# A streaming-encoder block with expert retrieval: two query quarters keep their memory, a row ring of five and then nine buffers, early local products, a shared last norm

## What was changed

The ring has five buffers up to slot 55 and nine from slot 56 on; four of the nine lie in the memory of the output weights, free once the second chunk's mixing product (`y` 2) is done. What the first quarter of the query matrix stands in is no longer part of the ring, so that the quarter is loaded once and used by units 0 and 5; unit 6 and unit 7 load theirs into the places where units 5 and 6 loaded before. Local memory is laid out anew, and the subkeys share it, their last part loaded behind `q_ps` 3. The first eight experts of the first head are found from an 8 x 8 table of sums, ahead of the full top 16. The window projection of the second chunk and a first eighth of `forgets(4)` stand ahead of where they stood, and so do `normed_rows(0)` and slot 0 on ScalarE. At the end the residual x is added by TensorE within the accumulating bank, ScalarE squares the bank itself, VectorE multiplies it with the norm's weights meanwhile, and the two engines share the last scaling. There are four diagonal buffers in place of six.

```diff
-RING = 7
-DIAGS = 6
+RING = 5
+DIAGS = 4
+WIDE = 56
+BUFFER = [s % RING for s in range(WIDE)]
+BUFFER += [[5, 6, 7, 8, 1, 2, 3, 4, 0][(s - WIDE) % 9] for s in range(WIDE, PH * TOPK)]
+LANDED = [16 * BUFFER[:s + 1].count(BUFFER[s]) for s in range(PH * TOPK)]
...
-        rings = [m[:, n * 2 * D:(n + 1) * 2 * D] for m, n in ((wq_a_mem, 0), (wq_a_mem, 1), (pool_mem, 0), (pool_mem, 1), (pool_mem, 2), (pool_mem, 3))]
+        rings = [m[:, n * 2 * D:(n + 1) * 2 * D] for m, n in ((pool_mem, 0), (pool_mem, 1), (pool_mem, 2), (pool_mem, 3))]
         rings.append(pool_mem[:, 3 * chunk:3 * chunk + 2 * D])
+        rings += [wout[:, 2 * n:2 * n + 2, :].rearrange("p c n -> p (c n)") for n in range(4)]
...
-        wq_of = [wq_a, wq_b, wq_c, w_gate, w_gate, wzi[:, 0], wzi[:, 1], w_gate]
+        wq_of = [wq_a, wq_b, wq_c, w_gate, w_gate, wq_a, wzi[:, 0], wzi[:, 1]]
...
             sp.wait_ge(S["z"], BLOCKS)
-            queries_in(5)
+            queries_in(6)
...
             sp.wait_ge(S["i"], BLOCKS)
-            queries_in(6)
-            sp.wait_ge(S["q_ps"], 5)
             queries_in(7)
...
             def gather(s):
 
-                if s >= RING:
+                if s >= WIDE + 4:
+                    pool.wait_ge(S["vd"], s - 9 + 1)
+                elif s >= WIDE:
+                    pool.wait_ge(S["y"], 2)
+                elif s >= RING:
                     pool.wait_ge(S["vd"], s - RING + 1)
                 elif s == 0:
-                    pool.wait_ge(S["q_ps"], 1)
+                    pool.wait_ge(S["part"], 2)
                 elif s == 2:
-                    pool.wait_ge(S["part"], 2)
-                elif s == 4:
                     pool.wait_ge(S["swkv"], 2)
...
+            def second_chunk_finish():
+
+                dve.wait_ge(S["xsq"], 4)
+                v.tensor_tensor(xs[1], bank(B_ACC[1]), gf, ALU.mult)
...
+                v.tensor_scalar(xs[1][:, 0:HW // 2], xs[1][:, 0:HW // 2], root, None, ALU.mult).then_inc(S["fin"], 1)
...
+                first_of = cand8.rearrange("p m n -> p (m n)")
+                s.step(v.tensor_tensor(cand8, v12[:, 0, 0:8].unsqueeze(2).broadcast_to([P, 8, 8]),
+                                       v12[:, 1, 0:8].unsqueeze(1).broadcast_to([P, 8, 8]), ALU.add))
+                s.step(v.max(best[:, 0:8], first_of))
...
+                locate(0, 0, 8, 5)
...
+            def last_squares():
+                act.wait_ge(S["vd"], NHK)
+                f(st_flat, bank(B_ACC[1]), ACT.Square, accum_out=sumsq[:, 3:4]).then_inc(S["xsq"], 1)
...
+            def x_joined():
+                for half in range(2):
+                    mm(bank(B_ACC[1])[half * T:(half + 1) * T], ident[:, half * T:(half + 1) * T], xs[1], start=False, stop=False)
...
             peer_queries(0)
             peer_turned(0)
             peer_scores(0)
+            window_projected(1)
             peer_queries(1)
             normed_rows(0)
             peer_turned(1)
+            forgets(4, 0, 1)
             peer_scores(1)
             peer_queries(2)
-            window_projected(1)
             slot(0)
             peer_turned(2)
-            forgets(4, 0, 2)
+            forgets(4, 1, 2)
```

More of the change, by code:

```diff
@@ L165, in build @@
         ez, rz, ff, acc, ffo, kk, vp, kd = (gates_mem[:, n * HW:(n + 1) * HW] for n in range(DC))
[L166 to L169, removed]
+        keys_early = 3 * 4 * NKEYS
+        local_mem = sb("local_mem", [P, keys_early + DC * HW])
+        skT = local_mem[:, 0:4 * 4 * NKEYS].rearrange("p (n k) -> p n k", k=NKEYS)
+        own_mem = local_mem[:, 4 * 4 * NKEYS:]
+        kdo, vo = (own_mem[:, n * HW:(n + 1) * HW] for n in range(2))
+        qT, kT, qb, attn = (own_mem[:, 2 * HW + n * HG * T:2 * HW + (n + 1) * HG * T].rearrange("p (h t) -> p h t", h=HG) for n in range(4))
+        swq, kvn_mem = (own_mem[:, 4 * HW + n * 2 * P:4 * HW + (n + 1) * 2 * P] for n in range(2))
         kvn = kvn_mem.rearrange("p (n d) -> p n d", n=2)
-        dec, pick = (local_mem[:, D + 5 * HW + n * (LEVELS + 1) * T:D + 5 * HW + (n + 1) * (LEVELS + 1) * T].rearrange("p (n t) -> p n t", t=T) for n in range(2))
+        dec, pick = (own_mem[:, 5 * HW + n * (LEVELS + 1) * T:5 * HW + (n + 1) * (LEVELS + 1) * T].rearrange("p (n t) -> p n t", t=T) for n in range(2))
         ke = pick[:, 0:LEVELS]
@@ L183, in build @@
         mix_hg = qn[:].rearrange("p n (k t) -> p (n k) t", t=T)
-        skT = sb("skT", [P, 2 * PH, NKEYS])
-        h2_a = local_mem[:, 0:D]
+        h2_a = sb("h2", [P, D])
         diag = sb("diag", [P, DIAGS, T])
         cand = sb("cand", [P, TOPK, TOPK])
+        cand8 = diag[:, DIAGS - 1].rearrange("p (m n) -> p m n", m=8)
         rest = sb("rest", [P, 2, TOPK * TOPK])
@@ L207, in build @@
         w_q, w_gate, w_swq, w_swkv = streamed(0, HW), streamed(2 * chunk, HW), streamed(chunk, HW), streamed(3 * chunk, KV)
-        rings = [m[:, n * 2 * D:(n + 1) * 2 * D] for m, n in ((wq_a_mem, 0), (wq_a_mem, 1), (pool_mem, 0), (pool_mem, 1), (pool_mem, 2), (pool_mem, 3))]
+        rings = [m[:, n * 2 * D:(n + 1) * 2 * D] for m, n in ((pool_mem, 0), (pool_mem, 1), (pool_mem, 2), (pool_mem, 3))]
         rings.append(pool_mem[:, 3 * chunk:3 * chunk + 2 * D])
+        rings += [wout[:, 2 * n:2 * n + 2, :].rearrange("p c n -> p (c n)") for n in range(4)]
         u, vr = [r[:, 0:D] for r in rings], [r[:, D:2 * D] for r in rings]
         wq_a = wq_a_mem[:].rearrange("p (c n) -> p c n", c=DC)
-        wq_b, wq_c = (m[:, 0:DC * HW].rearrange("p (c n) -> p c n", c=DC) for m in (gates_mem, local_mem))
-        wq_of = [wq_a, wq_b, wq_c, w_gate, w_gate, wzi[:, 0], wzi[:, 1], w_gate]
+        wq_b, wq_c = (m.rearrange("p (c n) -> p c n", c=DC) for m in (gates_mem[:], local_mem[:, keys_early:]))
+        wq_of = [wq_a, wq_b, wq_c, w_gate, w_gate, wq_a, wzi[:, 0], wzi[:, 1]]
         natural = [wout[:, k, :] for k in range(BLOCKS)]
@@ L219, in build @@
         xs = [xs_a[:], rz]
-        h2 = [h2_a, x2[:, 0].rearrange("p c t -> p (c t)")]
+        h2 = [h2_a[:], x2[:, 0].rearrange("p c t -> p (c t)")]
         gf = ez
@@ L240, in build @@
         wq_in = [sem(f"wq_in{n}") for n in range(PH)]
-        uv_in = [sem(f"uv_in{n}") for n in range(RING)]
+        uv_in = [sem(f"uv_in{n}") for n in range(9)]
         v_in = [sem(f"v_in{n}") for n in range(2)]
@@ L245, in build @@
                                  "O osq oms ors on ON mixhg y x1 xsq xpr xms xrs xroot XT hT q_ps qn qT_ps qnT s_ps ss_sb "
-                                 "H2 h2 sx gx rows gates dot diag vd xf fin").split()}
+                                 "H2 h2 sx gx rows gates dot diag vd xf fin fin_b").split()}
         act_steps, dve_steps = sem("act_steps"), sem("dve_steps")
@@ L306, in _ @@
             load(iota[:], a["c_iota"], L["iota_in"])
-            load(skT[:], a["subkeysT"], L["sk_in"])
+            load(skT[:, 0:12], a["subkeysT"][:, 0:12], L["sk_in"])
             sp.wait_ge(S["ss"], BLOCKS)
             load(wout[:], a["w_out"], L["wout_in"])
-            queries_in(2, 0, 2)
+            queries_in(2, 0, 1)
             sp.wait_ge(S["i"], 3)
@@ L322, in _ @@
             sp.wait_ge(S["kdv"], 1)
-            queries_in(2, 2, DC)
+            queries_in(2, 1, DC)
             sp.wait_ge(S["part"], 2)
@@ L327, in _ @@
             load(st[:], a["alibi"][1], L["alibi_in"])
+            sp.wait_ge(S["q_ps"], 3)
+            load(skT[:, 12:16], a["subkeysT"][:, 12:16], L["sk3_in"])
             sp.wait_ge(S["i"], 5)
@@ L338, in _ @@
             sp.wait_ge(S["i"], BLOCKS)
-            queries_in(6)
-            sp.wait_ge(S["q_ps"], 5)
             queries_in(7)
[L342 to L345, removed]
+            sp.wait_ge(S["fin"], 1)
+            for half in range(2):
+                sp.dma_start(a["out"][0:T, half * HW:(half + 1) * HW], xs[0][half * T:(half + 1) * T, :]).then_inc(L["out_sem"], 16)
+            sp.wait_ge(S["fin"], 2)
+            sp.wait_ge(S["fin_b"], 1)
+            sp.dma_start(a["out"][T:, 0:HW], xs[1][0:T, :]).then_inc(L["out_sem"], 16)
             sp.wait_ge(L["out_sem"], 64)
@@ L548, in inverse_norm @@
                 dve.sem_inc(S["xms"], 1)
-                if k in (0, 3):
-                    dve.wait_ge(S["xrs"], k // 3 + 1)
+                if k == 0:
+                    dve.wait_ge(S["xrs"], 1)
                     inverse_root(nc, s, root, mean, tmp)
@@ L564, in grown_state, with first_chunk_x, first_chunk_finish @@
                 done.then_inc(S["state"], 1)
[L566 to L574, removed]
+            def first_chunk_x():
+                dve.wait_ge(S["vd"], NHK // 2)
+                v.tensor_tensor(xs[0], xs[0], bank(B_ACC[0]), ALU.add).then_inc(S["xf"], 1)
+            def first_chunk_finish():
+                inverse_norm(2, B_ACC[0])
+                dve.wait_ge(L["gf_in"], 16)
+                v.scalar_tensor_tensor(xs[0], xs[0], xstat[:, 1, 2:3], gf, ALU.mult, ALU.mult).then_inc(S["fin"], 1)
+            def second_chunk_finish():
+                dve.wait_ge(S["xsq"], 4)
```

(93 more changed lines are left out.)

14 lines of the change are left out of this document (6 added, 8 removed).

## The computation

```python
for l in range(DEPTH):
    h = _rmsnorm(x, norm1_g[l])
    proj = h @ w_in[l]
    hg_out = _hgrn2_group(...)          # gated linear recurrence over chunks of 64
    sw_out = _swa_group(...)            # sliding-window attention, own and previous chunk
    x = x + jnp.concatenate([hg_out, sw_out], axis=-1) @ w_out[l]
    x = x + _peer(_rmsnorm(x, norm2_g[l]), peer_wq[l], peer_subkeys[l], peer_u[l], peer_v[l])
return _rmsnorm(x, final_norm_g)

def _peer(h, wq, subkeys, u, v):        # 8 heads, 128 x 128 product keys, 16 experts a head
    q = (ht @ wq).reshape(T, PEER_HEADS, PEER_DKEY)
    s1 = jnp.einsum('thd,hnd->thn', q[..., :PEER_HALF], subkeys[:, 0])
    s2 = jnp.einsum('thd,hnd->thn', q[..., PEER_HALF:], subkeys[:, 1])
    v1, i1 = lax.top_k(s1, PEER_TOPK)
    v2, i2 = lax.top_k(s2, PEER_TOPK)
    cand = (v1[..., :, None] + v2[..., None, :]).reshape(T, PEER_HEADS, PEER_TOPK * PEER_TOPK)
    sc, ci = lax.top_k(cand, PEER_TOPK)
    ...
        act = jax.nn.gelu(jnp.einsum('td,thkd->thk', xb, u[ib]).astype(jnp.float32), approximate=False)
        a = (act * gb).astype(xb.dtype)
        return jnp.einsum('thk,thkd->td', a, v[ib])
```

## The kernel as it stood

| | |
|---|---|
| median of 3 runs | 584.83 us (584.72 to 586.01) |
| the profiled execution's own time | 584.34 us |
| span of its slowest core | 582.5 us (cores 574.7 to 582.5) |
| TensorE, VectorE, ScalarE, GpSimd busy | 448.8, 345.2, 223.2, 151.4 us |
| gathers: bytes, share of 16 DMA engines | 134.23 MB, 68.0% |
| other loads: bytes, share | 42.72 MB, 21.9% |
| chain that ended last, by engine | DMA 38%, PE 32%, DVE 14%, ACT 10%, issue 3% |

### One profiled run, no edit

How to read it: one execution, slowest core, us unless ns; L and a number is a source line. 1 busy time by engine, 2 the same in 40 slices (tenths; PEclk the granted TensorE clock), 3 DMA queues, 4 the chain that set the end, 5 groups by cost and what they waited for, 6 DMA issues and landing times.

```text
span 582.5 us, 5613 instructions; the slowest of 8 cores (574.7 to 582.5 us)
## 1 busy us (share of the span) xinstructions
PE 448.8 (77%) x1798; PEld 166.5 (29%) x1798; DVE 345.2 (59%) x829; ACT 223.2 (38%) x589; POOL 151.4 (26%) x139
## 2 busy tenths in 40 slices
PE   3979999999797989988898793856746675566674
PEld 1433545446532334332324240310211130001111
DVE  0184267447649569877884587377456547644344
ACT  0224533113335654556565142533232422422223
POOL 0100111010422234333334142333343333323320
PEclk9988999999999899998899796755695586555568
DMA  8999991346799899999999999999999999999993
GB/s 235 317 321 315 309 348 66 126 163 236 269 324 332 268 321 337 331 336 326 328 342 352 336 340 328 326 349 339 338 337 339 328 345 340 345 339 331 335 348 130
DMA packets 26956, 177.29 MB, mean 304 GB/s; under 512 B 3952, under 2 KB 3952, under 8 KB 9136
## 3 DMA queue, kind: packets, MB, share of 16 engines
q0 software_dynamic: 18720, 134.23, 68.0%
q1 hardware_dynamic: 8208, 42.72, 21.9%
HBM read 176.41 MB, written 0.52 MB: 304 GB/s over the span
## 4 chain that ended last, share of the span: by engine, by line
DMA 38%; PE 32%; DVE 14%; ACT 10%; issue 3%; SPq 1%; POOL 0%; DVEq 0%; ACTq 0%; POOLq 0%
DMA pool<-peer_uv,rows 32%; PE ps L1533 9%; PE ps L1253 5%; PE ps L1493 4%; PE ps L1266 4%; DVE pool L687 4%; DMA lb<-hg_lb_logits 3%; DMA xblk<-xT 3%; PE ps L1465 2%; ACT diag L1057 1%; SPq L253 1%; ACT L1051 1%; ACT L1060 1%; ACT wts L1054 1%; PE ps L1280 1%
## 5 line engine op out<-in xcount | busy, mean ns | idle before, releaser
L1533 PE MATMUL ps<-pool,diag 128*64 128x512 f32 x360 | 128.3, 799 | 64.8 <-ACT diag L1057 64.6
L366 POOL DMA_INDIRECT pool<-peer_uv,rows x90 | 96.7, 1075 | 178.0 <-PE ps L1533 168.7
L1051 ACT ACTIVATE dots<-dots 128x1 f32<-128x1 f32 x128 | 25.8, 201 | 181.1 <-DVE pool L687 123.6
L687 DVE SCALAR_TENSOR_TENSOR pool<-pool,xblk 128x1024 f32<-128x1024 f32 x45 | 55.1, 1225 | 63.6 <-DMA pool<-peer_uv,rows 63.6
L1533 PE MATMUL ps<-wq_a,diag 128*64 128x512 f32 x152 | 56.5, 835 | 39.5 <-ACT diag L1057 39.3
L1253 PE MATMUL ps<-wzi,xblk 128*128 128x512 f32 x128 | 66.4, 661 | 11.5 <-DMA wzi<-w_z 10.1
L1533 PEld LDWEIGHTS ps<-pool,diag 128*64 128x64 f32 x360 | 22.7, 164 | 153.3 <-ACT diag L1057 139.9
L687 DVE SCALAR_TENSOR_TENSOR pool<-pool,local_mem 128x1024 f32<-128x1024 f32 x45 | 54.7, 1224 | 18.2 <-DMA pool<-peer_uv,rows 17.3
L366 POOL DMA_INDIRECT wq_a<-peer_uv,rows x35 | 39.7, 1133 | 96.9 <-PE ps L1533 83.8
L1266 PE MATMUL ps<-wzi,xblk 128*128 128x512 f32 x128 | 61.7, 618 | 0.0
L1057 ACT ACTIVATE diag<-tables,wts 128x64 f32<-128x64 f32 x128 | 44.5, 348 | 4.2
(11 more groups left out here) (251 smaller groups left out, 555.9 us busy)
## 6 DMA issues: line engine op xcount, KB each, us to landing
xblk<-xT SPq DMA_DIRECT2D x8, 512.0 KB, 7.9
wout<-x SPq DMA_DIRECT2D x8, 512.0 KB, 29.3
wout<-w_out SPq DMA_DIRECT2D x1, 4096.0 KB, 21.7
pool<-w_query SPq DMA_DIRECT2D x2, 2048.0 KB, 10.9
wzi<-w_query SPq DMA_DIRECT2D x2, 2048.0 KB, 15.0
wzi<-w_z SPq DMA_DIRECT2D x4, 512.0 KB, 9.9
wzi<-w_i SPq DMA_DIRECT2D x4, 512.0 KB, 15.3
pool<-w_q SPq DMA_DIRECT2D x1, 2048.0 KB, 26.4
```

The source lines that it names most:

```text
L366: pool.indirect_dma_start(rings[s % RING], None, a["peer_uv"], bass.IndirectOffsetOnAxis(ap=at, axis=0)).then_inc(uv_in[s % RING], 16)
L687: v.scalar_tensor_tensor(u[n % RING], u[n % RING], 1.0, h2[g], ALU.mult, ALU.mult, accum_out=dots[:, n:n + 1]).then_inc(S["dot"], 1)
L1051: s.step(f(dots[:, n:n + 1], dots[:, n:n + 1], ACT.Gelu))
L1533: done = mm(bank(B_ACC[g])[half * T:(half + 1) * T], diag[:, n % DIAGS], vr[n % RING][:, half * HW:(half + 1) * HW], start=(m == 0), stop= ...
```

## Measured

The edit saved 0.79% of the run time.

The changed kernel took 581.97 us (median of 10 runs, 580.11 to 598.57) against 585.96 us (10 runs, 584.72 to 588.19). The ratio to the kernel before is 0.9921, with a 95% interval of 0.9903 to 0.9939: 4.6 us less (0.0079 x 586), 3.6 to 5.7. In some executions the cores of one die or both showed a lower granted clock (0.73 to 0.81 against 0.82 to 0.86) and took longer, which is the 598.57 here; the last two experiments were hit most, and of them only the cores at the usual clock are compared.

The account below looks back on a forecast made before the run. Bytes on the DMA engines, 99% busy from 370 to 570 us, were taken to set the end; -6.2 - 2 + 5 - 1 = -4.2 us gave 580.6 us, 8 times in 10 between 574.5 and 587.5.

Parts of the forecast that it names:

- 2 MB load left out: Query quarter load at 343 us removed: 2.1 MB at 339 GB/s, 6.2 us less of the bound resource.
- early start: Gather 1, started at 145.8 us, freed some 2.5 us earlier by the 8 x 8 table, slot 0 following: 2 us less.
- ring of five up to slot 55: Gathers can't run ahead and stalls before 337 us go uncovered: two gathers less what the next load fills, 5 us more.
- end: After the last product, the addition leaves the path and the last scaling is halved: 1.0 us less.
- nearly full: Between 200 and 300 us VectorE (20.8 of 25 us) and TensorE (22.0) are nearly full, so both sides limit.
- nine buffers from slot 56 on bring nothing: From slot 56 on nine buffers gain nothing, since seven kept the DMA at 99%.
- The way to the other side: At 160-340 us, five-deep ring: TensorE and VectorE wait 12 us, not 5; 588 us; slower by over 0.2%: 0.28.

Follow-up runs that it names:

- the last two experiments: Changed kernel with seven buffers, not nine, from slot 56 on: 600.58 us; changed kernel with the old 16 x 16 search for the first eight experts: 599.35 us.
- after, late start: Changed kernel with the old order of work at the start of the slots and the old search for the first eight experts: 587.84 us, ratio 1.0024.

## Afterwards

### Why the prediction was right, and which of its terms were not

The prediction was 580.6 us, 4.2 us less than the kernel before; the change saved 4.6 us. It was a sum of four terms. Two of them were mis-sized in opposite directions, by 4 and by 3 us, and that the sum came out within half a microsecond is luck:

```
term                                predicted     measured
2 MB load left out                    -6.2      -6.2 (taken out of the kernel before), -6.7 (put back into the changed one)
early start                           -2        -6.0 (put back in the changed kernel, ring of five)
ring of five up to slot 55            +5        +8.0 (put into the kernel before, old order of work)
end                                   -1.0      -1.0 (trace)
sum                                   -4.2      -5.2 from the terms, -4.6 as a whole
```

**The main cause of the gain is the load that is left out.** With this 2 MB load put back alone the changed kernel took 588.3 us and not 582.0, a ratio of 1.0036 (1.0021 to 1.005) to the kernel before, and so was slower than the kernel before. With it taken out alone (the last query unit then multiplies with the quarter that already lies there, and finds other experts), the kernel before took 579.8 us and not 586.0. The step read that the DMA engines are 99% busy at 339 GB/s up to the last gather, so that bytes are time; both runs show it. The load was issued at 343 us, and all of its 6.4 to 6.8 us in the traces are seen between the products of slots 50 and 65. That a load goes out on another engine's queue than the gathers doesn't make it free: the Trainium skill says in "DMA: Bandwidth & Descriptors", section "Issuing engines are not separate DMA queues", that such transfers interleave on the same 16 DMA engines, and the trace agrees, with 6 us for 2.1 MB.

**The start was the step that failed.** The prediction had gather 1 leave some 2.5 us earlier by the 8 x 8 table, slot 0 follow it, and 2 us come of that. Gather 1 did leave 2.8 us earlier (2.7 us behind gather 0 and not 5.5), but slot 0 did not follow it. In the changed kernel with the old search in place of the table, gather 1 left at 5.5 us and slots 0 and 1 still released their buffers at the same 16.7 and 18.9 us (19.5 and 24.1 in the kernel before). The end of that kernel was not told apart from the changed one's: over the cores with a granted clock of 0.82 or more its mean span was 576.8 us and that of the changed kernel 576.7, each with a scatter of 2 to 3 us from core to core. So of the 6.0 us that the whole start is worth, nearly all is the order of work, which the sum put at nothing. In the kernel before TensorE made the second chunk's window projection between the third unit's queries and slot 0, and ScalarE scaled its result ahead of slot 0's Gelu. Timeline of the kernel before:

```profile
151.21 3.72 PE L1357 MATMUL ps<-pool,xblk 128*128 128x256 f32 x16
...
154.97 0.47 ACT L958 ACTIVATE local_mem<-ps,own_root 128x256 f32<-128x256 f32 x1 [5.32 <-PE ps L1357]
...
155.82 1.28 ACT L1051 ACT_TABLE_LOAD   x1
...
158.08 1.08 PE L1533 MATMUL ps<-wq_a,diag 128*64 128x512 f32 x4 [3.15 <-ACT diag L1057]
```

and of the kernel after:

```profile
152.33 1.28 ACT L1101 ACT_TABLE_LOAD   x1
...
155.07 1.03 PE L1593 MATMUL ps<-pool,diag 128*64 128x512 f32 x4
...
156.38 0.94 POOL L378 DMA_INDIRECT pool<-peer_uv,rows  x1 [8.95 <-PE ps L1593]
```

Before, ScalarE waited 5.32 us for the projection, then loaded the Gelu's table, and TensorE in turn waited 3.15 us for the diagonal. After, the table is loaded at 152.3 us and TensorE goes into slot 0 without a wait. (The Trainium skill gives about 1283 ns for such a load in "ScalarE: Activation LUTs", section "What ACT_TABLE_LOAD costs"; both rows have 1.28 us.) The idle time of TensorE in the stretch from 150 to 160 us fell from 3.15 us to 0.35. TensorE of the kernel before works 43 to 48 of every 50 us from 150 to 300 us, and a lead stays a lead: counted from gather 0, slot 1 is released 5.1 us earlier and slot 20 4.6. With the old order of work and the old search put back, the changed kernel took 587.8 us and not 582.0. How the lead reaches an end that the DMA engines bound is seen in the bytes that they moved, counted up to some time behind gather 0 (MB, mean over the 8 cores of one execution, good to about 0.1):

```
                      before   after   before, ring of five   after, late start
up to 20 us            39.2     39.6          39.2                  37.5
20 to 90 us            22.9     21.7          20.7                  22.0
90 to 205 us           38.8     38.7          38.1                  38.5
sum up to 205 us      100.9    100.0          98.0                  98.0
```

In a ring the count of gathers is tied to the count of products, and with five buffers the early start is 2.0 MB by 205 us, or 5.8 us at 339 GB/s. That is the 6.0 us. What it brings with a ring of seven was not run.

**The ring's price was right in kind and too small.** The prediction counted two gathers of run-ahead, 6 us, less something for the next load. The ring of five put alone into the kernel before cost 8.0 us (594.0 us and not 586.0). By the table above 2.2 MB, about two gathers, are missing in the stretch from 20 to 90 us, at whose end the slots are still level with the kernel before (slot 20 at 89.4 us and 89.6): that is the run-ahead which the step named, and nothing of it is made good again, where the step let the next load fill a part. Another 0.7 MB, or 2 us, is missing between 90 and 205 us, while VectorE waits for rows and the slots fall 6.3 us behind (slot 46 at 181.6 us and 175.3); the sum had no term for it. (The step's "nearly full" from 200 to 300 us was read from 275 to 300 us alone; over the whole stretch VectorE of the kernel before was busy for 78 of 100 us and TensorE for 91.) In the changed kernel the loss can be followed too: VectorE's wait for rows between 160 and 345 us, core 4,

```profile
DVE pool L727 <- DMA pool<-peer_uv,rows: 27.0, 18, 5.2
```

against 8.3 us in three waits on core 0 before (over all cores 19.2 to 27.0 us against 3.9 to 10.7), and a lead of 4.6 us at slot 20 that is 0.3 at slot 46 and a lag of 0.9 at slot 50. At slot 50 the changed kernel stands 5.6 us better than the kernel before with a ring of five, and that is the start.

**The end** was right: the addition is off the path and the last scaling is shared, 6.4 us from the last product to the end of the span and not 7.4.

**That nine buffers from slot 56 on bring nothing** fits what was measured, within some 1.5 us. With seven buffers there in the changed kernel, the mean span of the cores with a granted clock of 0.82 or more was 4.3 us below that of the kernel before, and with nine 4.4 us below. The chain of waits of the kernel after shows what nine do there:

```profile
385.51 23.90 DMA wout<-peer_uv,rows
...
541.37 23.71 DMA pool<-peer_uv,rows
```

A gather takes some 24 us from issue to landing where the chain of the kernel before has some 17 with its seven buffers, at the same 336 to 339 GB/s: the queue is longer and no faster.

The four terms were measured in two different kernels (the ring in the kernel before, the start in the changed one, the load in both), and add up to -5.2 us where the whole is -4.6 with an interval of 3.6 to 5.7. The ring's 8.0 us hold for the old order of work and the start's 6.0 us for the ring of five; the early start without the short ring was not run, so neither stands for itself. Together they are 0.9 MB less moved by 205 us, a loss of 2.6 us, and 2.6 - 6.2 - 1.0 is the -4.6 us that was measured; the bytes are known to about 0.3 us.

The way to the other side that was named, a ring of five that starves the crowded stretch for 12 us, came in part true: by itself that ring cost 8 us, and the start, counted too low, paid for most of it.

### What to carry to other kernels

Where the DMA engines are full to the end, every byte that need not be moved is worth its time, and memory taken from a gather ring to keep a loaded matrix is a trade of bytes against slack: here 2.1 MB won 6.2 us and two buffers of seven cost 8.0, so the trade alone is a loss, and it paid only with the work moved ahead of the first slot. Price both sides by themselves before you make it. To read such a trade, don't compare the ends but the time at which each slot of the ring is released; the places where the curve of one kernel leaves the other's name the causes. And look for an engine's idle time just where a long chain begins: here TensorE's 3 us of waiting at the first slot came with a lag of some 5 us at slot 1, and with a ring of five some 6 us of it stood at the end.

### What the runs showed of the hardware

The depth of the ring in the stage that the DMA engines bound changes the latency of a gather (between 380 and 560 us a median of 17.3 us from issue to landing with seven buffers and of 23.3 with nine) and not the rate (336 to 339 GB/s): 3.0 us for each of the two further buffers, about what one gather costs at that rate. In the crowded stretch (160 to 345 us) of the kernel before the DMA engines were 98% busy at 328 GB/s, and 95% busy at 315 GB/s with a ring of five; those three points, or 13 GB/s over 185 us, are 7.1 of the 8.0 us of the shorter ring. A share so near to full does not say that there is slack to give away.
